# A mixer iteration in another order: Silu table ahead, pooled product in another bank, next block's norm later

### What does this kernel compute?

```python
h = rms_norm(x, norm1_g) * (1 + scale1) + shift1
proj = h @ w_in                                   # 1024 -> 2576
u_pool, r_q, r_k, r_v, r_g, g_q, g_k, g_v, g_a, g_g = jnp.split(proj, offsets, axis=-1)
y_pool = causal_multiscale_pool(u_pool, pool_w, pool_scale)
o_ret = unchunk(head_rms(chunkwise_retention(rq, rk, rv)))          # 4 heads, rotary on rq, rk
y_ret = silu(r_g) * o_ret
log_alpha = log_sigmoid(g_a @ gla_wa2 + gla_ba) / 16
o_gla = unchunk(head_rms(chunked_gla(gq, gk, gv, log_alpha))) * gla_norm_g
y_gla = silu(g_g) * o_gla
x = x + gate1 * (concatenate([y_pool, y_ret, y_gla], axis=-1) @ w_out)
h = rms_norm(x, norm2_g) * (1 + scale2) + shift2
u = causal_depthwise_conv(h @ w_up, conv_w, conv_b)                 # 1024 -> 2 * 2816
a, g = jnp.split(u, 2, axis=-1)
x = x + gate2 * ((silu(g) * a) @ w_down)
```

### Which lines change?

On TensorE, the transposes of y come right after the r_g projection and no longer wait for ScalarE's copy of the pooled product; the pooled product follows them and is written to the upper half of bank 4, where it waits for the copy of the block ahead. The g_g projection comes next, then `p_ga`, then the statistics (`p_st`), which now come in that order. In iterations without an output projection the cumulative decay moves behind the first input projection. On ScalarE, a small Silu is put ahead of the wait for r_g, and the Exp of the norm moves behind the softplus of the decay. On VectorE, the scaling into `hT` moves from the end of an odd iteration to the next even iteration, behind the first part of the output projection, and y's first product comes ahead of the product for q and k of the gated part.

```diff
--- before.py
+++ after.py
@@ -571,6 +571,13 @@
                                yT[:, (t - 2) // 2 % 2, k, :], start=(k == 0), stop=(k == KC - 1))
         p_wo.up(ins)
 
+    def pe_cs(e, n):
+        e.wait_ge(a_spb.sem, n + 1)
+        e.matmul(ps[6][:, 192:384], tri, spb[:, :, 0:48], start=True, stop=True)
+        for q in range(2):
+            ins = e.matmul(ps[6][:, 384 + q:385 + q], spb[:, 2 * q:2 * q + 2, :], one32, start=True, stop=True)
+        p_cs.up(ins)
+
     def pe_iter(e, l, t):
         g = 16 * l + t
         c = t + 1
@@ -598,16 +605,13 @@
             e.wait_ge(v_qkg.sem, 16 * l + min(t, 15) + 1)
             if st_duo(t - 1) is not None:
                 e.wait_ge(a_ln.sem, 8 * l + st_duo(t - 1) + 1)
+            e.wait_ge(a_pm.sem, 16 * l + min(t, 16))
             if not in_c(t):
                 e.wait_ge(v_x.sem, n_x(l, t - 1, 0))
             pe_wo(e, l, t, 0)
 
-        if in_c(t):
-            e.wait_ge(a_spb.sem, n + 1)
-            e.matmul(ps[6][:, 192:384], tri, spb[:, :, 0:48], start=True, stop=True)
-            for q in range(2):
-                ins = e.matmul(ps[6][:, 384 + q:385 + q], spb[:, 2 * q:2 * q + 2, :], one32, start=True, stop=True)
-            p_cs.up(ins)
+        if in_c(t) and in_w(t):
+            pe_cs(e, n)
 
         if len(mods(l, t)):
             e.wait_ge(v_mod.sem, 1)
@@ -644,6 +648,8 @@
                 e.wait_ge(a_ga.sem, 8 * l + ga_duo(t - 1) + 1)
             e.wait_ge(v_rb.sem, n)
             pe_proj(e, c, 256, 640, 5, p_qkr)
+            if not in_w(t):
+                pe_cs(e, n)
 
             e.wait_ge(a_sgr.sem, n); e.wait_ge(a_sgg.sem, n)
             pe_proj(e, c, 640, 1024, 2)
@@ -653,7 +659,7 @@
             pe_proj(e, c, 0, 256, 6, p_u)
 
             e.wait_ge(v_x.sem, n_x(l, t, 0))
-            e.wait_ge(v_qkg.sem, n)
+            e.wait_ge(v_qkg.sem, n); e.wait_ge(a_pm.sem, nn(g))
             if st_duo(t - 1) is not None:
                 e.wait_ge(a_ln.sem, 8 * l + st_duo(t - 1) + 1)
             pe_proj(e, c, 1408, 1792, 4, p_qkg)
@@ -686,26 +692,17 @@
             pe_proj(e, c, 1024, 1408, 2, p_gr)
 
         if in_t(t):
-            e.wait_ge(a_pool.sem, g + 1)
-            for a in range(2):
-                ins = e.matmul(ps[7][:, 128 * a:128 * a + 128], PWblk[:, a, :], pooledT[:, a, :], start=True, stop=True)
-            p_pm.up(ins)
-
-        if in_c(t):
-            pe_proj(e, c, 2192, 2576, 3, p_gg)
-
-        if in_t(t):
-            e.wait_ge(v_y.sem, g + 1); e.wait_ge(a_pm.sem, g + 1)
+            e.wait_ge(v_y.sem, g + 1); e.wait_ge(a_pool.sem, g + 1)
             for i in range(6):
                 ins = e.transpose(Y7[:, i, :], ybuf[:, 128 * i:128 * i + 128], ident)
             p_yt.up(ins)
-
-        if st_duo(t) is not None:
-            e.wait_ge(a_sq.sem, 8 * l + st_duo(t) + 1)
-            e.wait_ge(v_qkg.sem, nn(n + 1 if in_c(t) else 0))
-            for k in range(KC):
-                ins = e.matmul(ps[4][:, 0:256], onesb, sq[:, k, :], start=(k == 0), stop=(k == KC - 1))
-            p_st.up(ins)
+            e.wait_ge(a_pm.sem, g); e.wait_ge(v_x.sem, n_x(l, t, 0))
+            for a in range(2):
+                ins = e.matmul(ps[4][:, 256 + 128 * a:384 + 128 * a], PWblk[:, a, :], pooledT[:, a, :], start=True, stop=True)
+            p_pm.up(ins)
+
+        if in_c(t):
+            pe_proj(e, c, 2192, 2576, 3, p_gg)
 
         if ga_duo(t) is not None:
             if t == -2:
@@ -716,6 +713,13 @@
             for k in range(KC):
                 ins = e.matmul(ps[5][:, 0:256], Win[:, k, 2176:2304], hT[:, ga_duo(t) % 2, k, :], start=(k == 0), stop=(k == KC - 1))
             p_ga.up(ins)
+
+        if st_duo(t) is not None:
+            e.wait_ge(a_sq.sem, 8 * l + st_duo(t) + 1)
+            e.wait_ge(v_qkg.sem, nn(n + 1 if in_c(t) else 0)); e.wait_ge(a_pm.sem, nn(g + 1))
+            for k in range(KC):
+                ins = e.matmul(ps[4][:, 0:256], onesb, sq[:, k, :], start=(k == 0), stop=(k == KC - 1))
+            p_st.up(ins)
 
     def pe_ffn(e, l):
 
@@ -861,8 +865,6 @@
             du = 8 * l + st_duo(t - 1)
             e.wait_ge(p_st.sem, du + 1); e.wait_ge(a_rstd.sem, du)
             a_ln.up(e.activation(lnv, ps[4][:, 0:256], AF.Ln, bias=epsc, scale=1.0))
-            e.wait_ge(a_ln.sem, du + 1); e.wait_ge(g_n1.sem, du)
-            a_rstd.up(e.activation(rstd, lnv, AF.Exp, scale=-0.5))
         if in_c(t):
 
             e.wait_ge(p_gl.sem, n + 1)
@@ -871,6 +873,11 @@
             a_e1.up(e.activation(spb[:, :, 0:48], ps[6][:, 0:192].rearrange("p (h d) -> p h d", h=4), AF.Exp, scale=-1.0))
             e.wait_ge(a_e1.sem, n + 1)
             a_spb.up(e.activation(spb[:, :, 0:48], spb[:, :, 0:48], AF.Ln, bias=onec, scale=1.0))
+        if st_duo(t - 1) is not None:
+            du = 8 * l + st_duo(t - 1)
+            e.wait_ge(a_ln.sem, du + 1); e.wait_ge(g_n1.sem, du)
+            a_rstd.up(e.activation(rstd, lnv, AF.Exp, scale=-0.5))
+        if in_c(t):
             e.wait_ge(p_cs.sem, n + 1); e.wait_ge(v_qkg.sem, n); e.wait_ge(g_R.sem, nn(n - 1))
             e.activation(ebn[:, 0:192], ps[6][:, 192:384], AF.Exp, bias=lnscc, scale=1.0)
             e.activation(ebn[:, 192:384], ps[6][:, 192:384], AF.Exp, scale=-1.0)
@@ -900,13 +907,14 @@
             e.wait_ge(p_pool.sem, g + 1); e.wait_ge(p_pm.sem, g)
             a_pool.up(e.copy(pooledT, ps[7][:, 0:256].rearrange("p (a t) -> p a t", a=2)))
         if in_c(t):
+            e.activation(kcol[:, 5:6], onec, AF.Silu)
             e.wait_ge(p_gr.sem, n + 1); e.wait_ge(v_y.sem, nn(n - 1))
             a_sgr.up(e.activation(sg[:, c % 2, 0:384], ps[2][:, 0:384], AF.Silu))
         if in_t(t):
             e.wait_ge(p_pm.sem, g + 1)
             if t >= 4:
                 e.wait_ge(p_wo.sem, n_wo(l, 2 * (t // 2) - 1, 1))
-            a_pm.up(e.copy(yT[:, t // 2 % 2, 0:2, 128 * (t % 2):128 * (t % 2) + 128], ps[7][:, 0:256].rearrange("p (a t) -> p a t", a=2)))
+            a_pm.up(e.copy(yT[:, t // 2 % 2, 0:2, 128 * (t % 2):128 * (t % 2) + 128], ps[4][:, 256:512].rearrange("p (a t) -> p a t", a=2)))
         if in_c(t):
             e.wait_ge(p_gg.sem, n + 1)
             a_sgg.up(e.activation(sg[:, c % 2, 384:768], ps[3][:, 0:384], AF.Silu))
@@ -1067,6 +1075,13 @@
             v_mk.up(e.tensor_tensor(STm, ps01[:, :].rearrange("p (h t) -> p h t", h=8), causal.unsqueeze(1).broadcast_to([128, 8, 128]), ALU.mult))
         if in_w(t):
             dve_wo(e, l, t, 0)
+
+        if t == -3 or (t >= 0 and ga_duo(t) is not None):
+            du = 0 if t == -3 else ga_duo(t)
+            e.wait_ge(g_n1.sem, 8 * l + du + 1); e.wait_ge(p_gg.sem, nn(16 * l + 2 * du - 2)); e.wait_ge(p_ga.sem, nn(8 * l + du - 1))
+            for k in range(KC):
+                ins = e.tensor_scalar(hT[:, du % 2, k, :], xn[:, k, :], a12[:, l, 0, k:k + 1], modT[:, l, k:k + 1], ALU.mult, ALU.add)
+            v_h.up(ins)
         if in_t(t):
             e.wait_ge(p_ds.sem, g + 1); e.wait_ge(g_R.sem, g); e.wait_ge(g_zero.sem, l + 1)
             if t == 1:
@@ -1087,13 +1102,14 @@
         if in_t(t):
             e.wait_ge(a_sqo.sem, g + 1)
             v_ss.up(e.tensor_reduce(ss, sqO.rearrange("p (h v) -> p h v", h=8), AX.X, ALU.add))
-        if in_c(t):
-            e.wait_ge(p_qkg.sem, n + 1); e.wait_ge(a_eb.sem, n + 1)
-            v_qkg.up(e.tensor_tensor(qkt[:, 8:16, 0:48], ps[4][:, 0:384].rearrange("p (c d) -> p c d", c=8), ebn.rearrange("p (c d) -> p c d", c=8), ALU.mult))
         if in_t(t):
             e.wait_ge(a_rs.sem, g + 1)
             v_y1.up(e.tensor_tensor(sqO.rearrange("p (b h v) -> p b h v", b=2, h=4), O01.rearrange("p b (h v) -> p b h v", h=4),
                                     rs8.rearrange("p (b h) -> p b h", b=2).unsqueeze(3).broadcast_to([128, 2, 4, 96]), ALU.mult))
+        if in_c(t):
+            e.wait_ge(p_qkg.sem, n + 1); e.wait_ge(a_eb.sem, n + 1)
+            v_qkg.up(e.tensor_tensor(qkt[:, 8:16, 0:48], ps[4][:, 0:384].rearrange("p (c d) -> p c d", c=8), ebn.rearrange("p (c d) -> p c d", c=8), ALU.mult))
+        if in_t(t):
             e.wait_ge(v_y1.sem, g + 1); e.wait_ge(a_sgr.sem, g + 1); e.wait_ge(a_sgg.sem, g + 1); e.wait_ge(p_yt.sem, g)
             v_y.up(e.tensor_tensor(ybuf, sqO, sg[:, t % 2], ALU.mult))
         if in_w(t):
@@ -1105,12 +1121,6 @@
             for h in range(2):
                 ins = e.tensor_copy(qz[64 * h:64 * h + 64, :, h, :].rearrange("p (a q) t -> p a q t", a=2), T6v[64 * h:64 * h + 64, :, 0])
             v_tr.up(ins)
-        if st_duo(t - 1) is not None:
-            du = st_duo(t - 1)
-            e.wait_ge(g_n1.sem, 8 * l + du + 1); e.wait_ge(p_gg.sem, nn(16 * l + 2 * du - 2)); e.wait_ge(p_ga.sem, nn(8 * l + du - 1))
-            for k in range(KC):
-                ins = e.tensor_scalar(hT[:, du % 2, k, :], xn[:, k, :], a12[:, l, 0, k:k + 1], modT[:, l, k:k + 1], ALU.mult, ALU.add)
-            v_h.up(ins)
         if in_t(t):
             e.wait_ge(p_yt.sem, g + 1)
             if t >= 4:
```

(26 more changed lines are left out.)

### Where does the old version spend its time?

How to read it: one execution, slowest core, us unless ns; L and a number is a source line. 1 busy time by engine, 2 the same in 40 slices (tenths; PEclk the granted TensorE clock), 3 DMA queues, 4 the chain that set the end, 5 groups by cost and what they waited for, 6 DMA issues and landing times.

```text
span 1802.5 us, 29013 instructions; the slowest of 8 cores (1787.7 to 1802.5 us)
## 1 busy us (share of the span) xinstructions
PE 1591.4 (88%) x10357; PEld 949.7 (53%) x10440; DVE 1000.4 (55%) x1457; ACT 687.1 (38%) x1046; POOL 598.9 (33%) x533
## 2 busy tenths in 40 slices
PE   0967899988699999999997899989689999999897
PEld 0955676666344444444444666666534444444356
DVE  2016555655477732888423555565557753588744
ACT  0015444444255430445203444454435441245421
POOL 1036223321443441344315433221343443244400
PEclk9999899999799999999998999999989999999999
DMA  9594222223345442644475322100154443444263
GB/s 166 167 233 90 37 37 45 45 37 54 51 79 82 71 72 39 113 74 79 64 136 105 60 36 37 31 1 2 36 95 81 72 75 65 84 73 80 40 156 108
DMA packets 53835, 135.48 MB, mean 75 GB/s; under 512 B 5184, under 2 KB 21824, under 8 KB 53696
## 3 DMA queue, kind: packets, MB, share of 16 engines
q0 software_dynamic: 32880, 102.85, 34.4%
q1 hardware_dynamic: 20816, 30.76, 5.6%
HBM read 228.05 MB, written 8.39 MB: 131 GB/s over the span
## 4 chain that ended last, share of the span: by engine, by line
PE 80%; DVE 6%; issue 5%; DMA 4%; ACT 3%; POOL 2%; DVEq 0%; ACTq 0%; SPq 0%; POOLq 0%
PE ps L741 32%; PE ps L561 12%; PE ps L762 11%; PE ps L570 7%; PE ps L795 4%; PE ps L529 4%; DMA arena<-ada_w 3%; DVE arena L1112 2%; PE ps L754 2%; POOL arena L447 2%; DVE arena L1050 1%; PE ps L682 1%; DMA arena<-w_up 1%; PE ps L707 1%; PE ps L607 1%
## 5 line engine op out<-in xcount | busy, mean ns | idle before, releaser
L741 PE MATMUL ps<-arena 128*128 128x512 bf16 x2758 | 610.6, 381 | 24.7 <-DVE arena L1050 21.2
L741 PEld LDWEIGHTS ps<-arena 128*128 128x128 bf16 x2816 | 276.5, 98 | 358.0 <-issue 29.8
L497 POOL TENSOR_TENSOR arena<-arena 128x1024 bf16<-128x1024 f32 x88 | 207.5, 2358 | 357.5 <-ACT arena L955 357.5
L561 PE MATMUL ps<-arena 128*128 128x384 bf16 (+1 forms) x1792 | 300.1, 324 | 0.4 <-issue 0.4
L951 ACT ACTIVATE arena<-ps,arena 128x1024 f32<-128x1024 f32 x176 | 212.5, 1208 | 221.5 <-PE ps L741 221.2
L1152 DVE SCALAR_TENSOR_TENSOR arena<-ps,arena 128x1023 f32<-128x1023 f32 x176 | 225.3, 1280 | 116.3 <-ACT arena L951 116.3
L1155 DVE SCALAR_TENSOR_TENSOR arena<-ps,arena 128x1022 f32<-128x1022 f32 x176 | 224.9, 1278 | 9.2
L561 PEld LDWEIGHTS ps<-arena 128*128 128x128 bf16 x1792 | 174.0, 100 | 96.4 <-issue 9.6
L762 PE MATMUL ps<-arena 128*128 128x512 bf16 x904 | 198.7, 379 | 2.0 <-DVE arena L1170 0.8
L1170 DVE SCALAR_TENSOR_TENSOR arena<-ps,arena 128x512 f32<-128x512 f32 (+1 forms) x72 | 49.5, 691 | 220.4 <-PE ps L762 150.6
L570 PE MATMUL ps<-arena 128*128 128x256 bf16 x1024 | 138.8, 296 | 31.7 <-DVE arena L1118 20.3
(11 more groups left out here) (139 smaller groups left out, 1662.6 us busy)
## 6 DMA issues: line engine op xcount, KB each, us to landing
arena<-w_up POOLq DMA_DIRECT2D x88, 512.0 KB, 5.2
arena<-w_down POOLq DMA_DIRECT2D x32, 704.0 KB, 9.7
arena<-ada_w POOLq DMA_DIRECT2D x80, 256.0 KB, 5.3
arena<-w_in POOLq DMA_DIRECT2D x16, 644.0 KB, 20.6
arena<-xT SPq DMA_DIRECT2D x8, 1024.0 KB, 20.2
arena<-ada_w SPq DMA_DIRECT2D x16, 512.0 KB, 3.7
outT<-arena SPq DMA_DIRECT2D x8, 1024.0 KB, 4.2
arena<-w_out SPq DMA_DIRECT2D x10, 512.0 KB, 3.8
```

What stands on the lines that cost most here:

```text
L497: g_act.up(e.tensor_tensor(actb[:, j, :], Y[:, j % 2, 0, :], Y[:, j % 2, 1, :], ALU.mult))
L561: ins = e.matmul(ps[bank][:, 0:c1 - c0], hT[:, c // 2 % 2, k, 128 * (c % 2):128 * (c % 2) + 128], Win[:, k, c0:c1], start=(k == 0), stop=( ...
L741: ins = e.matmul(PAIR[u % 3][:, 512 * tb:512 * tb + 512], wu[:, J % 3, k, 128 * q:128 * q + 128], h2[:, k, 512 * tb:512 * tb + 512], start ...
```

### How long did it take before?

| What | Value |
|---|---|
| Median of three runs | 1801.63 us (1801.46 to 1807.69) |
| The profiled execution | 1803.67 us, span of its slowest core 1802.5 us |
| Spans of the 8 cores | 1787.7 to 1802.5 us, granted clock 0.969 to 0.977 |
| PE, DVE, ACT, POOL busy | 88%, 55%, 38%, 33% of the span |
| Chain that ended last | PE 80%, DVE 6%, issue 5%, DMA 4%, ACT 3%, POOL 2% |
| PE busy in lines 561 and 570 (projections) | 300.1 us and 138.8 us |
| Granted clock, 224.10 to 227.40 us | 0.51 |
| Granted clock, 265.00 to 268.00 us | 0.53 |
| Granted clock, 236.00 to 247.40 us | 1.00 |

### What did the forecast say?

It took in-order TensorE (PE) as ending the mixer's chain, so its idle time there counts. Removed waits 56 us, less 18 us new waits, net 38, plus 14 us clock: 52 us, to 1750 us, range 1730 to 1775 us.

### Faster or slower?

New time over old: 0.9767, so faster.

The kernel after takes 0.9767 times as long as the one before (95% interval 0.9746 to 0.9788), which is 42 us of 1801.63 us. The runs compared took 1757.37 and 1761.16 us, the second of them the profiled one. In other runs the cores of one die, or of both, ran at a lower clock and took longer, so the ratios leave these runs out, and where every run of a kernel was of that kind (the last two experiments) only cores 0 to 3, which kept their clock, are compared.

A forecast was written before the change was run, and what follows sets the result against it.

The forecast's parts named there:

- The two waits, 48.1 us: Steady mixer: TensorE's waits before y's transposes (27.8 us) and before every second output projection (20.3 us) both go.
- The clock, 14 us: Output projection behind the two waits: some drops from 2.4 to 1.2 GHz go with the idle time, gaining 14 us.
- The new wait for the softplus, 18 us: Steady mixer: new TensorE idle behind ScalarE's softplus and behind the statistics, 0.6 us each, takes back about 18 us.
- The decay of the first iterations, 8 us: First iterations of a layer: the decay's matmuls no longer wait for ScalarE's softplus, an estimated 8 us over both layers.
- The slower way: Even iterations: moved scaling delays VectorE, TensorE waits over 2 us before transposes, clock falls: 1815 us; slower, chance 0.03.
- The sum of 52 us: Whole kernel: net 38 us from waits removed less new waits, plus 14 us from the clock, giving 1750 us.

The follow-up runs named there:

- the last two experiments: The kernel after with the end of TensorE's iteration as before, 1786.12 us; the kernel after with the first iterations' decay put back, median 1853.44 us.

### Why the prediction held, and where its terms were off

**The main cause.** The kernel became 42 us faster because two waits of TensorE in the steady mixer went, and each is worth more with the other gone. One, 0.92 us before y's transposes, 27.8 us in all, was for ScalarE's copy of the pooled product behind a late Silu table load. The other, 1.43 us before every second output projection, 20.3 us in all, was for VectorE, which scaled the next block's norm ahead of the copy of y. With only the small Silu added to the kernel before, the first was gone but the second grew to 32.5 us, 2.5 us each; behind one of these the clock stayed at 0.53 for 6.2 us, against 0.51 for 3.3 us behind a wait of 1.43 us in the kernel before, and the ratio was 0.9987. With only the scaling moved it was 0.9875. With both it was 0.9703, 1746.55 us. So these two edits explain the whole gain, and the rest of the change cost about 11 us of it.

**The two waits, 48.1 us.** The prediction counted both as gone. That was right: 24.2 us before the transposes of y (31.5 to 7.3 us) and all of the 20.3 us went. It gave as the reason that the transposes of y, in their new place and with the pooled product in another bank, no longer need ScalarE. That is only one of two sufficient reasons: the kernel after with its small Silu taken out again still had a ratio of 0.979, and the kernel before with the Silu ahead had the transposes start without a wait.

**The clock, 14 us.** The prediction expected some drops of the clock to go with the waits. Before, the granted clock was 0.51 (the lower level, 1.2 GHz) in the 3.3 us behind the wait of 1.43 us; after, it was 1.00 from 192 to 251 us. On core 0, the slowest in both profiles, the output projection's busy time fell from 138.8 to 126.8 us, 12 us. But there it had been longest: on core 5 it fell from 130.4 to 126.9 us, and the median of the eight cores from 132 to 128 us. So the term was right in kind, and near in size only on the slowest core.

**The new wait for the softplus, 18 us.** ScalarE must load the Exp table and compute the softplus of the decay before TensorE's decay matmuls, and the prediction put 0.6 us of waiting on each step. Measured were 0.75 us in the odd-to-even step, 10.5 us in all, and 0.42 us with 0.35 us behind it in the other, where 0.32 and 0.20 us had stood before; net about 13 us. ScalarE's table load back to Exp is what it waits for. The Trainium skill (ScalarE: Activation LUTs, What ACT_TABLE_LOAD costs) gives about 1283 ns for a load and about 1380 ns more for a drain. The trace agrees on the first, 1.28 us; the next activation starts 1.30 us after the load did, and the load follows the work ahead of it within 0.02 us, so no time for a drain shows here, and the measurement decides.

**The decay of the first iterations, 8 us: this step failed.** The prediction moved the decay's matmuls behind an input projection and counted their wait as gone. The waits for the softplus (11.4 us over both layers) went, but TensorE then reached the modulation's weights before the DMA had brought them, and that wait grew from 50.0 to 60.6 us. With the decay put back in the kernel after, the softplus waits were 19.8 instead of 10.5 us, the waits for weights 52.1 instead of 60.8 us (both on core 2), and cores 0 to 3 stood at a median of 1759.6 us against 1755.1 us. That is 4.5 us, where two runs of the kernel after differ by 3.4 us. The move mostly turned one wait into another. Which one depends on the rest of the order: with the decay moved but the end of TensorE's iteration as before, the weights cost only 53.1 us, but one output projection waited 4.7 us for GpSimd, and that kernel gained no more than the one with the two edits alone.

**A loss that the prediction did not have.** It took the new order at the end of TensorE's iteration as free. The transposes of y, now ahead of the g_g projection, let that start 1.75 us after the r_g projection instead of 1.41 us, while TensorE comes to the next iteration no later; so ScalarE's chain of Silu, table load and softplus ends 0.34 us later against it. A steady pair took 36.5 us with the new order and 36.1 us with the old one (means of three pairs on core 2). With the old order put back in the kernel after, the median of cores 0 to 3 was 1746.0 us over nine runs, and 1755.1 and 1751.7 us in two runs of the kernel after: the order costs some 7 us. The pairs explain about 6 us (0.4 us, seven pairs, two layers). On core 2 the waits for weights (53.1 us against 60.8 us) and those before y's transposes (3.7 us against 7.3 us) were shorter too, and others longer; these were not taken apart. The swap of the statistics and `p_ga`, which the prediction did not price, moved a wait of the first iterations from the one (16.7 to 1.0 us) to the other (0 to 13.1 us).

**The slower way.** The prediction feared that the scaling, in its new place, would hold back VectorE's rotary products and with them the transposes of q and k. In the steady iterations these start without a wait. In the first iterations they do wait 5.6 us longer on core 0 (11.9 us against 6.3 us), with one long wait in each layer, 4.22 and 4.43 us. The scaling alone does not bring it: with nothing but the scaling moved they waited 3.9 us in all, and VectorE does no scaling in the iteration of the 4.43 us. There a short VectorE product took as long as a GpSimd one beside it. How long it lasts is a matter of where the two meet: on core 1 of the same run all these waits together were 4.2 us.

The sum of 52 us was thus 10 us too large: the decay gave little and the new order cost some 7 us that were not in it, while the softplus took 5 us less than was set aside. The last two overlap, as the delay by the new order is a part of the wait for the softplus. That 1750 us came so near is in part luck, as these errors have both signs.

### What carries over to other kernels?

When an engine waits at two places in one step for two engines, price the removals together: taking one away alone may lengthen the other, and here the clock stayed low for longer behind the longer wait (0.13% and 1.25% alone, 2.97% together). Before giving a result another PSUM bank and another order, look whether the producer is late for a reason that is cheaper to take away, here a table load that could be issued 1.3 us earlier with one small activation. And work put ahead of the head of a chain on another engine delays that whole chain, even if it fills an idle gap on its own engine.

### What did the runs show of the hardware?

- A VectorE product of two SBUF inputs, 192 columns wide, took 4.68 us against a median of 0.352 us when GpSimd's 4.63 us product had started 0.17 us ahead of it; in layer 1 one took 4.62 us beside a GpSimd product of 4.52 us. The Trainium skill (SBUF — State Buffer, SBUF: two separate sides) says that a VectorE instruction with two SBUF inputs and a GpSimd instruction that reads SBUF take turns at a shared pair of ports, held for a whole instruction. The trace agrees: the product ended at 981.43 us, GpSimd's at 981.21 us. In the kernel before, the product one line ahead of it took 2.80 us beside a GpSimd product of 4.52 us, so the collision was there already, and the change moved it to where it is longer.
- One small activation of another table set, put in an idle stretch of ScalarE, moved 1.28 us of load off the path; it cost 0.20 us.
- The clock fell behind some waits of TensorE and not behind others. Behind one of 2.51 us the granted clock was 0.53 for 6.2 us, behind one of 1.43 us it was 0.51 for 3.3 us, and behind other waits of 1.43 us (that at 305.47 us is one), and behind all fourteen of 0.50 to 0.57 us in the kernel with only the scaling moved, the output projection took its 1.91 us.
